# A hybrid decoder layer: attention mask and sinks added by VectorE instead of TensorE

## The edit

TensorE computes only q times k, with the queries' sign turned (rope scales q by -0.125). VectorE writes minus the sink into column 0 of the fp32 tile `pf` in SBUF, adds the mask (now 0 or +30000) to the PSUM scores on the way to `pf`, and takes the minimum of the row there; ScalarE's exp reads `pf` with scale -1 and that minimum as its bias and writes `pf` in place. The PSUM bank is released by the masking add and no longer by exp. `pf` is taken one step earlier. The cross-attention keeps its own path.

The small tensors change too: `sinkb` (16 bytes) gives way to `sinks` and `nsink` (32 bytes each), every tensor starting at a multiple of 64 bytes, and `SB_END` is 8 bytes lower. With that `tm_addr` goes from 217,024 to 217,088 and `tm_size`, rounded down to 64 bytes, from 12,352 to 12,224 bytes (three tiles of 4,096 bytes are 12,288). Mix tiles' loads use eight semaphores instead of six.

```diff
-    SB_END = 229376
+    SB_END = 229368
...
-    sinkb = sb("sinkb", [128, 8], BF16)
+    sinks = sb("sinks", [128, 8], F32)
+    nsink = sb("nsink", [128, 8], F32)
...
-    s_tM = [sig(f"mix_tile_landed{i}", 16) for i in range(6)]
+    s_tM = [sig(f"mix_tile_landed{i}", 16) for i in range(8)]
...
             for h2 in range(2):
-                o, c, hd = h2 * 256, 2 * g + h2, 4 * g + 2 * h2 + half
-                e.matmul(ps[:, b, o:o + 256], lhsT=identb, rhs=maskb[:, 0 if first else 1, :], start=True, stop=False)
-                e.matmul(ps[:, b, o + 1:o + 256], lhsT=qr[pl, c, blk * 128:(blk + 1) * 128],
-                         rhs=kk[pl, blk * 128 + 1:blk * 128 + 256], start=False, stop=False)
-                m = e.matmul(ps[:, b, o:o + 1], lhsT=identb, rhs=sinkb[:, hd:hd + 1], start=False, stop=True)
+                o, c = h2 * 256, 2 * g + h2
+                m = e.matmul(ps[:, b, o + 1:o + 256], lhsT=qr[pl, c, blk * 128:(blk + 1) * 128],
+                             rhs=kk[pl, blk * 128 + 1:blk * 128 + 256], start=True, stop=True)
             m.then_inc(*pe_full.tick(("bank", key), ("Sdone", H)))
...
+        def exps_masked(k):
+            i, f = r_soft.take(k), r_pf.take(k)
+            for s in seen.need(("max", k)):
+                e.wait_ge(*s)
+            for h2 in range(2):
+                e.activation(out=pf[f][:, h2, :], in_=pf[f][:, h2, :], func=AF.Exp, scale=-1.0,
+                             bias=soft[i][:, 0, h2:h2 + 1], accum_out=soft[i][:, 1, h2:h2 + 1]).then_inc(
+                    *act_prob.tick(("exp", k)))
...
+        def top_masked(H, i):
+            k, key = ("a", H, i), ("S", H, i)
+            blk, g, half = i // 4, i // 2 % 2, i % 2
+            t, f = soft[r_soft.take(k)], pf[r_pf.of(k)]
+            prev, held = r_soft.prev(k), r_pf.prev(k)
+            for s in seen.need(("bank", key), ("softread", prev) if prev is not None else None,
+                               ("pfread", held) if held is not None else None, ("nsink",), ("consts",)):
+                e.wait_ge(*s)
+            e.tensor_copy(out=f[:, :, 0], in_=nsink[:, 4 * g + half:4 * g + half + 3:2]).then_inc(*dve_soft.tick(("sinkcol", k)))
+            m = 0 if H == 0 and blk == 0 else 1
+            e.tensor_tensor(out=f[:, :, 1:256], in0=ps[:, B.of(key), :].rearrange("p (h n) -> p h n", h=2)[:, :, 1:256],
+                            in1=maskb[:, m:m + 1, 1:256].to_broadcast([128, 2, 255]), op=ALU.add).then_inc(
+                *dve_soft.tick(("masked", k), ("free", key)))
+            for s in seen.need(("masked", k)):
+                e.wait_ge(*s)
+            e.tensor_reduce(out=t[:, 0, :], in_=f[:, :, :], axis=AX.X, op=ALU.min).then_inc(*dve_soft.tick(("max", k)))
...
-                    rope(("q", H, c), ("qP", H, c), 512, 128, qr[:, c, :], 0.125,
+                    rope(("q", H, c), ("qP", H, c), 512, 128, qr[:, c, :], -0.125,
...
-    m_std = np.where(band, 0.0, NEG).astype(np.float32)
+    m_std = np.where(band, 0.0, -NEG).astype(np.float32)
```

More of the change, by code:

```diff
@@ L775, in scores @@
             b = open_bank(key, "s")
-            for s in seen.need(("qr", H, 2 * g), ("qr", H, 2 * g + 1), ("kA", H), ("kA", H, -1), ("kB", H), ("kB", H, -1), ("consts",), ("sinkb",)):
+            for s in seen.need(("qr", H, 2 * g), ("qr", H, 2 * g + 1), ("kA", H), ("kA", H, -1), ("kB", H), ("kB", H, -1)):
                 e.wait_ge(*s)
-            first = H == 0 and blk == 0
             for h2 in range(2):
-                o, c, hd = h2 * 256, 2 * g + h2, 4 * g + 2 * h2 + half
-                e.matmul(ps[:, b, o:o + 256], lhsT=identb, rhs=maskb[:, 0 if first else 1, :], start=True, stop=False)
-                e.matmul(ps[:, b, o + 1:o + 256], lhsT=qr[pl, c, blk * 128:(blk + 1) * 128],
-                         rhs=kk[pl, blk * 128 + 1:blk * 128 + 256], start=False, stop=False)
-                m = e.matmul(ps[:, b, o:o + 1], lhsT=identb, rhs=sinkb[:, hd:hd + 1], start=False, stop=True)
+                o, c = h2 * 256, 2 * g + h2
+                m = e.matmul(ps[:, b, o + 1:o + 256], lhsT=qr[pl, c, blk * 128:(blk + 1) * 128],
+                             rhs=kk[pl, blk * 128 + 1:blk * 128 + 256], start=True, stop=True)
             m.then_inc(*pe_full.tick(("bank", key), ("Sdone", H)))
@@ L1007, in conv_y, with exps @@
             sq_busy[0] = [("sqread", ("ssC", H, c)), ("sqread", ("ssC", H, c - 1)), ("sqc", H, c)]
-        def exps(k, key, m):
+        def exps_masked(k):
[6 more added lines that the diff above has]
+                    *act_prob.tick(("exp", k)))
+        def exps(k, key):
             i, f = r_soft.take(k), r_pf.take(k)
@@ L1083, in act_program @@
                     H, i = a
-                    exps(("a", H, i), ("S", H, i), None)
+                    exps_masked(("a", H, i))
                 elif kind == "AT":
@@ L1100, in act_program @@
                     H, i = a
-                    exps(("x", H, i), ("XS", H, i), None)
+                    exps(("x", H, i), ("XS", H, i))
                 elif kind == "XT":
@@ L1242, in conv_y, with top @@
                 *dve_conv.tick(("free", bk), ("y", H, c)))
-        def top(k, key, sink):
+        def top_masked(H, i):
[14 more added lines that the diff above has]
+            e.tensor_reduce(out=t[:, 0, :], in_=f[:, :, :], axis=AX.X, op=ALU.min).then_inc(*dve_soft.tick(("max", k)))
+        def top(k, key):
             t = soft[r_soft.take(k)]
@@ L1291, in dve_program @@
         e.memset(ones[:, :], 1.0).then_inc(*dve_const.tick(("ones",)))
+        for s in seen.need(("sinks",)):
+            e.wait_ge(*s)
+        e.tensor_scalar(out=nsink[:, :], in0=sinks[:, :], scalar1=-1.0, scalar2=None, op0=ALU.mult).then_inc(
+            *dve_const.tick(("nsink",)))
         e.memset(zprev[:, :, :], 0.0).then_inc(*dve_const.tick(("zprev0",)))
@@ L1346, in dve_program @@
                     H, i = a
-                    top(("a", H, i), ("S", H, i), True)
+                    top_masked(H, i)
                 elif kind == "XS":
                     H, i = a
-                    top(("x", H, i), ("XS", H, i), False)
+                    top(("x", H, i), ("XS", H, i))
                 elif kind == "R":
@@ L1463, in pool_program @@
         e.dma_start(out=maskb[:, :, :], in_=masks_d.ap()).then_inc(*s_const[0].tick(("consts",)))
-        e.dma_start(out=sinkb[:, :], in_=sinks_d.ap()).then_inc(*s_const[1].tick(("sinkb",)))
+        e.dma_start(out=sinks[:, :], in_=sinks_d.ap()).then_inc(*s_const[1].tick(("sinks",)))
         loads = tile_loads()
@@ L1685, in _host_consts @@
     band = (rel >= 0) & (rel < 128)
-    m_std = np.where(band, 0.0, NEG).astype(np.float32)
-    m_first0 = np.where(band & (ki >= 128), 0.0, NEG).astype(np.float32)
-    m_std[:, 0] = 0.0
-    m_first0[:, 0] = 0.0
+    m_std = np.where(band, 0.0, -NEG).astype(np.float32)
+    m_first0 = np.where(band & (ki >= 128), 0.0, -NEG).astype(np.float32)
     half = 32
```

## The computation

```python
def sliding_window_attention(q, k, v, sinks):
    ...
    k_band, v_band = band(kb), band(vb)      # previous and own block of 128 keys
    scores = jnp.einsum('bnqhgd,bnkhd->bnhgqk', qb, k_band).astype(jnp.float32) * (HEAD_DIM ** -0.5)
    in_window = (rel >= 0) & (rel < WINDOW)
    valid = in_window[None] & ((blk > 0) | (ki[None] >= BLOCK))
    scores = jnp.where(valid[None, :, None, None], scores, NEG_INF)
    sink = jnp.broadcast_to(sink, scores.shape[:-1] + (1,))
    probs = jax.nn.softmax(jnp.concatenate([scores, sink], axis=-1), axis=-1)[..., :-1]
    out = jnp.einsum('bnhgqk,bnkhd->bnqhgd', probs.astype(v.dtype), v_band)

def reference(...):
    h = h + 0.5 * swiglu(rms_norm(h, g_ffn1), w_ffn1_in, w_ffn1_out)
    u = rms_norm(h, g_mix); proj = u @ w_mix_in         # q, k, v and three conv parts
    attn = sliding_window_attention(rope(q), rope(k), v, sinks)
    conv = short_gated_conv(xc, gate_b, gate_c, conv_w)
    h = h + concatenate([rms_norm(attn), rms_norm(conv)]) @ w_mix_out
    h = h + memory_cross_attention(rms_norm(h), rms_norm(mem), w_xq, w_xkv, w_xo)
    h = h + 0.5 * swiglu(rms_norm(h, g_ffn2), w_ffn2_in, w_ffn2_out)
    return rms_norm(h, g_final)
```

## Where the time went without the edit

| | |
|---|---|
| time, median of 3 | 3058.97 us (3058.45 to 3087.53) |
| profiled execution | 3061.32 us, span 3059.8 us on core 3 |
| spans of the cores | 3040.0 to 3059.8 us, granted clock 0.977 to 0.981 |
| busy PE / DVE / ACT / POOL | 2850.2 / 1542.7 / 942.4 / 574.3 us |
| chain that ended last | PE 79%, issue 5%, DMA 5%, POOL 4%, DVE 4%, ACT 2% |

### Its profile

One profiled execution on the slowest core, in us unless ns is written; L12 is line 12 of the kernel. 1 busy time (PEld: TensorE's weight loads), 2 busy tenths in 40 slices (PEclk: granted clock), 3 DMA queues, 4 the chain that ended last, 5 costly groups with the idle time before them and its releaser, 6 DMA issues.

```text
span 3059.8 us, 48853 instructions; the slowest of 8 cores (3040.0 to 3059.8 us)
## 1 busy us (share of the span) xinstructions
PE 2850.2 (93%) x15854; PEld 1407.4 (46%) x15854; DVE 1542.7 (50%) x2752; ACT 942.4 (31%) x1968; POOL 574.3 (19%) x1913
## 2 busy tenths in 40 slices
PE   4899899999899999899989999999989999989997
PEld 2545444544454445444534445544444445445443
DVE  2354465455446455564435545475535655644433
ACT  3202333334323233442323324342323432433111
POOL 3100212111121112312111121311112111121103
PEclk9999999999899999999999999999999999989998
DMA  7744765675396556785568455795558657543752
GB/s 157 114 81 70 164 139 124 120 153 104 61 243 107 103 104 128 179 198 88 88 172 188 90 104 101 166 218 109 97 124 200 133 118 155 97 81 93 174 94 74
DMA packets 113863, 391.20 MB, mean 128 GB/s; under 512 B 13648, under 2 KB 15312, under 8 KB 113616
## 3 DMA queue, kind: packets, MB, share of 16 engines
q0 software_dynamic: 67248, 230.95, 46.1%
q1 hardware_dynamic: 46368, 157.13, 15.8%
HBM read 566.90 MB, written 52.04 MB: 202 GB/s over the span
## 4 chain that ended last, share of the span: by engine, by line
PE 79%; issue 5%; DMA 5%; POOL 4%; DVE 4%; ACT 2%; SPq 0%; POOLq 0%; DVEq 0%; ACTq 0%
PE ps L647 73%; PE ps L690 2%; PE ps L782 1%; DMA wt<-w_cx 1%; PE ps L797 1%; DMA xst<-h 1%; DVE xn L1150 1%; POOL sm L1449 1%; PE ps L781 1%; ACT pT L1023 1%; POOL sm L1452 1%; POOL sm L1455 1%; POOL sm L1444 1%; POOL sm L1459 1%; PE ps L784 1%
## 5 line engine op out<-in xcount | busy, mean ns | idle before, releaser
L647 PE MATMUL ps<-uF,wt 128*128 128x512 bf16 x5632 | 1305.3, 384 | 27.9 <-DVE sg L1122 27.8
L647 PEld LDWEIGHTS ps<-uF,wt 128*128 128x128 bf16 x5632 | 549.4, 99 | 668.2 <-issue 64.7
L647 PE MATMUL ps<-wt,act 128*128 128x512 bf16 x2816 | 633.1, 380 | 3.6 <-DMA wt<-w_ffn_out 2.9
L945 ACT ACTIVATE sg<-ps 128x512 f32<-128x512 f32 x374 | 215.8, 577 | 994.7 <-PE ps L647 967.3
L647 PEld LDWEIGHTS ps<-wt,act 128*128 128x128 bf16 x2816 | 274.0, 98 | 320.8 <-issue 11.1
L647 PE MATMUL ps<-uM,wt 128*128 128x512 bf16 x1600 | 376.9, 382 | 16.6 <-DMA wt<-w_cx 5.3
L1122 DVE SCALAR_TENSOR_TENSOR sg<-sg,ps 128x512 f32<-128x512 f32 x374 | 246.6, 659 | 288.0 <-ACT sg L945 287.1
L1137 DVE SCALAR_TENSOR_TENSOR hF<-ps,hF 128x512 f32<-128x512 f32 x256 | 176.1, 691 | 342.9 <-PE ps L647 324.8
L1130 DVE TENSOR_TENSOR act<-sg,ps 128x512 bf16<-128x512 f32 x352 | 242.1, 688 | 164.7 <-PE ps L647 144.9
L647 PEld LDWEIGHTS ps<-uM,wt 128*128 128x128 bf16 x1600 | 149.8, 98 | 187.3 <-issue 23.7
L1475 POOL DMA_DIRECT2D wt<-w_ffn_in x176 | 95.7, 548 | 608.5 <-PE ps L647 415.6
(11 more groups left out here) (161 smaller groups left out, 2389.8 us busy)
## 6 DMA issues: line engine op xcount, KB each, us to landing
wt<-w_ffn_in POOLq DMA_DIRECT2D x176, 512.0 KB, 9.0
wt<-w_ffn_out POOLq DMA_DIRECT2D x64, 512.0 KB, 6.9
hF<-x SPq DMA_DIRECT2D x32, 512.0 KB, 18.8
h<-hF SPq DMA_DIRECT2D x32, 512.0 KB, 11.2
hM<-h SPq DMA_DIRECT2D x32, 512.0 KB, 17.6
wt<-w_cx POOLq DMA_DIRECT2D x32, 512.0 KB, 7.3
wt<-w_mo POOLq DMA_DIRECT2D x32, 512.0 KB, 6.3
wt<-w_xq POOLq DMA_DIRECT2D x32, 512.0 KB, 5.9
```

The source lines that it names most:

```text
L647: m = e.matmul(out, lhsT=a, rhs=b, start=i == 0, stop=i == len(pairs) - 1)
L945: e.activation(out=t[:, 0:n], in_=ps[:, B.of(unit), 0:n], func=AF.Tanh, scale=0.5).then_inc(*act_gate.tick(("sg", unit)))
```

## On the chip

Change in run time: +1.2%.

The changed kernel takes 3104.2 us, against 3059.6 us before: 44.6 us slower by the medians. The ratio of the mean times is 1.012 (95% interval 1.006 to 1.018), or some 37 us, because one of the four runs before took 3087.5 us. The forecast was 3038 us, between 3012 and 3076.

A forecast was written before the change was run, and what follows sets the result against it. The prediction took TensorE to bound the kernel, busy for 2850 of 3060 us. Its terms summed as 3059 - 42 + 8 + 14 = 3039 us; it predicted 3038 us, between 3012 and 3076.

The forecast's parts named there:

- What TensorE saves: In 128 score tiles, two mask and two sink matmuls go, 330 ns a tile wholly on the path: 42 us less.
- What VectorE's work costs: In the score tiles, about 0.9 us more VectorE work each returns PSUM banks later now and then: 8 us more.
- What the ring costs: In four halves run two to a job, six late loads a half with two ring tiles: some 14 us more.
- The failed term: In the mix weights' ring, a load lands in 5.0 to 10.8 us, median 5.9; matmuls cover some 7 us.
- The forecast's way to a slower kernel: VectorE in score stages and the shallow ring stall TensorE 70 us, lowering its clock: 3088 us; slower by over 1% 0.21.
- the 22 us of the sum: Charges added for the whole kernel: 8 us for PSUM banks back late and 14 us for late ring loads.

## Review

### Why the prediction was wrong

**The main cause.** Two costs together outweigh the matmuls that went. VectorE's extra 0.85 us for each of 128 score tiles costs 53 us of the kernel's time (3017 us with the mask and sink matmuls merely left out, 3070 us with VectorE doing the masks and the weight ring kept at three tiles), and the ring that lost its third tile costs 34 us more (3070 to 3104 us; 27 to 31 us when the ring alone is cut in the kernel before, 3059.3 to 3085.8 us by the medians). The sum is -42 + 53 + 34 = +45 us; measured was +44.6 us. These are the steps of one way from the kernel before to the changed one, so they must add up; taken in another order the steps have other sizes, as shown below.

**What TensorE saves: the number right, by luck.** The forecast priced the two mask and two sink matmuls of a score tile by the spacing of like matmuls elsewhere, 330 ns, 42 us in all, and held that they lie wholly on the path. With them left out and nothing put in their place the kernel took 3017.2 us, 42 us less (ratio 0.987, 0.985 to 0.989). But the traces show two errors that cancel. In the kernel before a score tile took 0.92 us from its first matmul to the next work (start us, us, instruction, core 1):

```profile
1707.14 0.28 PE L781 MATMUL ps<-maskb,cbf 128*128 128x256 bf16 x1
1707.36 0.28 PE L782 MATMUL ps<-kB,qr 64*128 64x255 bf16 x1
...
1708.06 1.89 PE L647 MATMUL ps<-uM,wt 128*128 128x512 bf16 x8
```

and in the changed kernel 0.32 us:

```profile
1695.04 0.39 PE L781 MATMUL ps<-kA,qr 64*128 64x255 bf16 x2
1695.36 1.90 PE L648 MATMUL ps<-uM,wt 128*128 128x512 bf16 x8
```

Over the tiles of core 1 without a wait the medians are 0.91 and 0.32 us. So 0.59 us a tile went, 76 us in all, and not 42: between the queries' matmuls a mask matmul of 256 columns took about 0.21 us and not the 0.109 us of 32 such matmuls in a row, and the two matmuls of queries and keys came closer together too. The rest came back. When the matmuls were merely left out, the span of core 1 fell by 52.4 us (3053.8 to 3001.4 us) and the slowest core's by 42 us; in the eight stages with score tiles TensorE's waits on core 1 rose from 16.6 to 37.3 us, most of it for `mx` of VectorE and `pT` of ScalarE. That no idle time stood before these matmuls did not show that what is taken from them is kept.

**What VectorE's work costs: the step that failed.** The forecast sized the work rightly (some 0.9 us a tile; an add of 681 ns, a copy of 168 ns, and the minimum unchanged at 685 ns), expected VectorE to be 85 to 90% busy in the score stages, and charged 8 us for PSUM banks that come back later now and then. It was 53 us, at a load below the one expected. The Trainium skill's page "VectorE: DVE Perf Modes", section "The perf-mode tier table", gives a reduction and an fp32 tensor-tensor the same lowest rate from SBUF and from PSUM; the trace agrees for the reduction, 685 ns from either, so reading SBUF bought nothing.

The reason is in the order of the queue. Every engine walks the same list of slots in order, and TensorE needs small results from the middle of VectorE's. These are the first and the fourth of the score stages of core 1 and the sum of all eight, without mask matmuls and without extra work on VectorE (window, its length, busy time and instructions of PE, PEld, DVE, ACT and POOL, granted TensorE clock, DMA share, GB/s):

```profile
410.00:480.80 70.80, 63.93 (x397) 28.73 (x396) 46.01 (x113) 33.38 (x90) 9.21 (x25) 0.98 0.56 103
...
1268.00:1347.90 79.90, 76.05 (x405) 33.59 (x404) 55.54 (x122) 36.01 (x93) 14.34 (x43) 1.00 0.89 204
...
sum 612.30, PE 574.59 PEld 254.14 DVE 404.86 ACT 267.47 POOL 85.81; mean PE 71.82 PEld 31.77 DVE 50.61 ACT 33.43 POOL 10.73
```

The same with VectorE adding the masks and the ring whole:

```profile
406.90:483.50 76.60, 66.92 (x397) 29.36 (x397) 56.66 (x142) 34.28 (x90) 8.23 (x20) 0.93 0.54 95
...
1278.70:1366.70 88.00, 80.84 (x405) 34.56 (x404) 67.39 (x153) 36.93 (x93) 13.16 (x40) 0.94 0.80 183
...
sum 664.40, PE 602.86 PEld 260.07 DVE 497.97 ACT 275.24 POOL 80.56; mean PE 75.36 PEld 32.51 DVE 62.25 ACT 34.41 POOL 10.07
```

VectorE is busy 66% of the eight stages in the first kernel and 75% in the second; nowhere is it full. The stages take 52 us more, and the whole core 47 us more (3001.4 to 3048.7 us), so VectorE's cost lies there. TensorE's waits in them rise from 37.3 to 61.6 us. The second thing to see is the clock: over the eight stages 0.98 to 1.00 in the first kernel, 0.93 to 1.00 in the second. At 1.2 GHz for a share x of a stage the mean clock is 1 - x/2 and the work of half that time is lost, so (1 - clock) times the length is an estimate of the loss: 32 us over the eight stages against 1.4 us. By this estimate more than half of VectorE's cost is clock that TensorE lost around short waits, and the waits themselves are the rest.

One such place, the kernel with masks on VectorE and the ring whole, TensorE's timeline in the fourth stage (start us, us, instruction, idle before):

```profile
1296.50 1.89 PE L649 MATMUL ps<-uF,wt 128*128 128x512 bf16 x8
1299.10 0.38 PE L796 MATMUL ps<-cbf,pb 128*128 128x128 bf16 x4 [0.71 <-DVE t L1250]
1301.25 0.58 PE L796 MATMUL ps<-cbf,pb 128*128 128x128 bf16 x4 [1.77 <-DVE pb L1289]
...
1303.08 3.57 PE L649 MATMUL ps<-uM,wt 128*128 128x512 bf16 x8 [0.51 <-ACT pT L1032]
```

VectorE in the same microseconds has no gap over 0.2 us:

```profile
1293.26 2.48 DVE L1168 SCALAR_TENSOR_TENSOR hF<-hF,sm,gF 128x1024 f32<-128x1024 f32 x2
...
1296.78 0.68 DVE L1264 TENSOR_TENSOR pf<-ps,maskb 128x510 f32<-128x510 f32 x1
1297.57 0.69 DVE L1269 TENSOR_REDUCE soft<-pf 128x2 f32<-128x512 f32 x1
...
1300.49 0.62 DVE L1289 TENSOR_SCALAR pb<-pf,soft 128x255 bf16<-128x255 f32 x2
```

Two long scalings of the final norm, then a masked tile, more work for other tiles, and the probabilities `pb` for which TensorE waits come last. TensorE idles 0.71, 1.77 and 0.51 us within five, and the eight matmuls of 512 columns at 1303.08 take 3.37 us to the next start, where eight like them ahead of 1296.50 had taken 1.73 us. The granted clock in slices of 5 us:

```profile
1293.00:1298.00 5.00, 5.00 (x25) 2.07 (x23) 4.62 (x9) 0.54 (x1) 0.53 (x1) 1.00 1.03 209
1298.00:1303.00 5.00, 2.10 (x16) 0.90 (x14) 4.41 (x12) 4.26 (x10) 0.00 (x0) 0.83 1.04 260
1303.00:1308.00 5.00, 4.92 (x12) 1.75 (x13) 3.07 (x10) 0.94 (x4) 0.53 (x1) 0.50 1.05 269
1308.00:1313.00 5.00, 5.00 (x23) 1.92 (x22) 4.41 (x10) 1.57 (x5) 0.00 (x0) 0.99 1.03 295
```

Three microseconds of idle time are followed by 1.2 GHz for some five. The Trainium skill's page "TensorE: Matmul & The Clock Gate", section "A second HAM failure mode: psum-queue depth-cycling", describes such a case in a kernel that cycles through PSUM banks: TensorE idles briefly between groups of matmuls so often that its clock goes up and down, and the throughput suffers from the price paid between bursts. The trace agrees: behind 2.99 us of waits the eight matmuls at 1303.08 alone took 1.64 us more.

Was it the load, or that exp comes later after the scores? A spare copy and add of the same size on VectorE, placed behind the maximum where they delay no exp of their own tile, gave 3071 and 3073 us, against 3070 us with the real masking. The load on the queue is enough to explain it. And the 76 us of work that TensorE gave up had been hiding much of it: with the mask matmuls put back beside VectorE's add the extra work costs about 23 us (3081 to 3083 us against 3059.3 us), without them 53 us. VectorE is 74% busy in the score stages there as well, so its load is not the difference. Most of it is clock, by the same estimate: on core 1 the eight stages lose 8 us with the mask matmuls put back (4.5 us in the kernel before), against 32 us without them. A score stage that TensorE leaves sooner gives VectorE less time for more work; the forecast added the two as if they did not touch.

**What the ring costs: seen, but sized too small.** The forecast noticed that 128 bytes less (64 by a new tensor's slot, 8 by the lower end, the rest by rounding) leave two tiles of 4,096 bytes instead of three, named the halves that run two to a job, and charged 14 us: some 24 loads, each late by about half a microsecond, because a load lands in 5.9 us in the median and 7 us of matmuls cover it. Cut alone in the kernel before, the ring cost 27 to 31 us (ratio 1.0103, 1.0077 to 1.013); in the changed kernel 34 us. The failed term is the landing time: 5.0 to 10.8 us was the landing of the w_xq tiles, taken for all. There are fewer late loads and each is later: on core 1 of the changed kernel TensorE waited for w_q twice, 15.3 us together, and for all weights together 52.4 us, against 13.8 us with the ring of three tiles. The changed kernel's loads on core 1, ahead of the second half's score stage:

```profile
630.01 1.59 POOL L1505 DMA_DIRECT2D wt<-w_ffn_in  x3 [1.75 <-PE ps L648]
638.25 0.54 POOL L1505 DMA_DIRECT2D wt<-w_ffn_in  x1 [6.65 <-PE ps L691]
643.94 0.53 POOL L1505 DMA_DIRECT2D wt<-w_q  x1 [5.15 <-PE ps L648]
```

and TensorE's wait for the last of them, with the landing times of all w_q tiles:

```profile
660.02 3.41 PE L648 MATMUL ps<-uM,wt 128*128 128x512 bf16 x8 [7.13 <-DMA wt<-w_q]
...
DMA to landing us min/median/max: 5.1/9.7/18.9
```

Issued at 643.9 us behind four FFN tiles, with the DMA engines fully busy (a share of 1.01 from 640 to 660 us), it landed 16 us later. With three tiles in the ring this load was issued 25 us before its use (609.7 and 634.7 us in the kernel before), and the same crowd did not matter. Behind the stall TensorE is slow again, with a granted clock of 0.69 from 660 to 665 us: the eight matmuls at 660.02 take 3.24 us to the next start instead of 1.73, and the stretch from one half to the next grew by 8.7 us for a wait of 7.1 us.

**The range.** The time of 3104 us lies above the whole range of 3012 to 3076 us. The forecast's way to a slower kernel was just this pair, VectorE and the ring, at 70 us together with a lower clock, and 3088 us; slower by over 1% was given one chance in five. The pair measured 87 us (53 + 34), four times the 22 us of the sum.

### What to carry to other kernels

Price work that moves to another engine by the latest result the critical engine takes from that queue, not by the queue's mean load: at 66 to 75% busy, 0.85 us a tile cost 0.41 us a tile here, and 0.18 us a tile where TensorE had more of its own to do. Freed time on the critical engine is not kept if it was the slack of the others; test each half of such an exchange alone and both together (42 us off; 23 us on beside the mask matmuls, 53 us on without them). Price small matmuls by their spacing where they stand, between their own neighbours, and not in a row of like ones (0.59 us a tile and not 0.33). And work out every ring's depth after any new buffer: two 32-byte tensors in slots of 64 bytes, together with an end 8 bytes lower, took a third of the prefetch depth and 1% of the time, and laying both into one 64-byte slot gave it back.

### What the runs showed of the hardware

TensorE idled for 0.71, 1.77 and 0.51 us between 1298 and 1303 us, and its granted clock was then 0.50, that is 1.2 GHz, from 1303 to 1308 us. A load of 512 KB of w_q landed in 5.1 us at best, in 9.7 us in the median and in 16 us behind four others; the slowest took 18.9 us. Between matmuls of queries and keys a mask matmul of 256 columns took about 0.21 us of TensorE's time, where 32 matmuls of 256 columns in a row took 0.109 us each; why, no run shows.
